# Hybrid trunk: modulation products moved from VectorE and GpSimd to TensorE column tiles

## What was changed

The products of modulation run on TensorE: silu(c)[k], broadcast to 32 columns, is the stationary operand, and 512 columns of weights stream through each of four column tiles that write one bank (`pb[2]`). A block is a pass A (shift and scale, eight units of 1 MB) and a pass B (gate, four units of 1 MB), each begun by a product that adds the bias. Ahead of the mixer of layer 0 only its pass A is done; the other 40 units are distributed over the projection units of the two mixers by the table `ADA_SLOTS`, with the first block of layer 1 in the mixer of layer 0. ScalarE copies each finished pass to SBUF. GpSimd only issues the loads, of 1 MB each. The projections rotate over two banks instead of three. The gate rows of the mixer are broadcast between the sixth and the seventh projection unit, those of the experts are taken by VectorE after the residual add. The small constants and the silu are reordered on ScalarE's queue. The layer loops of all engines are written out.

```diff
-W_BANKS = 3
+W_BANKS = 2
-ADA_STEPS = 3 * KD
-ADA_BUFS = 3
+ADA_PASSES = [(0, 0, "A"), (0, 0, "B")]
+for _l in range(L):
+    ADA_PASSES += [(_l, 1, "A"), (_l, 1, "B")] + ([(_l + 1, 0, "A"), (_l + 1, 0, "B")] if _l + 1 < L else [])
+ADA_UNITS = [(n, k) for n, (_, _, part) in enumerate(ADA_PASSES) for k in range(0, KD, 1 if part == "A" else 2)]
+ADA_BUFS = 2
+ADA_START = KD
+ADA_SLOTS = {0: (1, 1, 1, 1, 1, 1, 1, 2, 2, 1, 1, 2, 1, 2, 2, 2, 1, 1, 1, 2, 1, 0, 0),
+             1: (0, 1, 1, 1, 1, 1, 1, 1, 1, 0, 1, 0, 1, 0, 1, 0, 1, 0, 0, 0, 0, 0, 0)}
...
@@ sync
-            ada_l0 = a["ada_w"][0].rearrange("(p k) (g c) -> g p k c", p=P, g=6)
-            for part in range(3):
-                if part == 2:
-                    sp.wait_ge(ada_sum, KD)
-                for k in range(0, KD, 2):
-                    sp.dma_start(ada_first[:, part % 2, k:k + 2, :], ada_l0[part, :, k:k + 2, :]).then_inc(first_in[part], 16)
-            with sp.Fori(0, L) as l:
+            ada_l0 = a["ada_w"][0].rearrange("(p k) c -> p k c", p=P)
+            for k in range(KD):
+                sp.dma_start(ada_first[:, k, :], ada_l0[:, k, 0:2 * D]).then_inc(first_in[k], 16)
+            for l in range(L):
...
@@ scalar
+            def ada_copy(u):
+                n = ADA_UNITS[u][0]
+                l, i, part = ADA_PASSES[n]
+                act.wait_ge(ada_used, u + 1)
+                A((ada_ffn if i else ada_mix)[:, "AB".index(part), :], pb[2][:, :], ACT.Copy).then_inc(ada_rows, 1)
...
+                for i in range(2):
+                    ada_copies(l, W_LX + i)
                 act.wait_ge(S["y_gated"], 2)
                 for i in range(4):
...
@@ gpsimd
+            def ada_load(u):
+                n, k = ADA_UNITS[u]
+                l, i, part = ADA_PASSES[n]
+                buf, c = (u - ADA_START) % ADA_BUFS, 3 * D * i
+                if u - ADA_START >= ADA_BUFS:
+                    pool.wait_ge(ada_used, u - ADA_BUFS + 1)
+                if part == "A":
+                    pool.dma_start(ada_w[:, buf, :], w[l, :, k, c:c + 2 * D]).then_inc(ada_full[buf], 16)
+                else:
+                    pool.dma_start(ada_w[:, buf, :].rearrange("p (k c) -> p k c", k=2),
+                                   w[l, :, k:k + 2, c + 2 * D:c + 3 * D]).then_inc(ada_full[buf], 16)
...
@@ vector
-            for v in range(ADA_STEPS):
-                part, k = divmod(v, KD)
-                if k == 0:
-                    dve.wait_ge(first_in[part], 64)
-                V.scalar_tensor_tensor(ada_acc[:, part, :], ada_first[:, part % 2, k, :], cact[:, k:k + 1],
-                                       ada_acc[:, part, :], ALU.mult, ALU.add).then_inc(ada_sum, 1)
-                dve.wait_ge(ada_sum, v + 1)
...
                     own(V.tensor_tensor(x[:, t, cols], x[:, t, cols], tmp[:, :], ALU.add), S["x_mid"], i + 1)
+                dve.wait_ge(ada_gate, 2 * l + 2)
+                for i in range(2):
+                    own(V.tensor_copy(gates[:, 512 * i:512 * i + 512], pb[6 + i][:, :]), S["gates_f"], i + 1)
...
@@ tensor
-            def ada(l, i, cols_bank, row_banks):
-                pe.wait_ge(ada_sum, ADA_STEPS * (2 * l + i + 1))
-                for c in range(2 * KD):
-                    ins = M(cols_bank[:, c:c + 1], ada_acc[:, c // KD, c % KD::KD], ones[:, 0:1], start=True, stop=True)
+            def ada_unit(u):
+                n, k = ADA_UNITS[u]
+                l, i, part = ADA_PASSES[n]
+                b = "AB".index(part)
+                if k == 0:
+                    pe.wait_ge(bias_in[b], 16 * (n // 2 + 1))
+                    if n:
+                        pe.wait_ge(ada_rows, n)
+                    M(pb[2][:, :], spread[:, :], ada_bias[:, b, :], start=True, stop=False, skip_group_check=True)
+                if u < ADA_START:
+                    pe.wait_ge(first_in[k], 16)
+                    w = ada_first[:, k, :]
+                else:
+                    buf = (u - ADA_START) % ADA_BUFS
+                    pe.wait_ge(ada_full[buf], 16 * ((u - ADA_START) // ADA_BUFS + 1))
+                    w = ada_w[:, buf, :]
+                for g in range(4):
+                    kk = k if part == "A" else k + g // 2
+                    ins = M(pb[2][32 * g:32 * g + 32, :], cact[:, kk:kk + 1].broadcast_to([P, 32]), w[:, 512 * g:512 * g + 512],
+                            start=False, stop=ada_ends(u), skip_group_check=True)
+                ins.then_inc(ada_used, 1)
+
+            def ada_cols(src, bank):
+                for kk in range(KD):
+                    for half in range(2):
+                        ins = M(bank[64 * half:64 * half + 64, 2 * kk:2 * kk + 2], src[:, 0, kk::KD], sel4[:, half::2],
+                                start=True, stop=True)
                 ins.then_inc(S["ada_cols"], 1)
+
+            def ada_gates(src, row_banks):
                 for half in range(2):
-                    ins = M(row_banks[half][:, :], ones[:, :], ada_acc[:, 2, 512 * half:512 * half + 512],
+                    ins = M(row_banks[half][:, :], sel2[:, half:half + 1].broadcast_to([P, P]), src[:, 1, :],
                             start=True, stop=True)
...
@@ project
                 ins.then_inc(pe_unit, 1)
+                for v in ada_units(l, i):
+                    ada_unit(v)
...
-            with pe.Fori(0, L) as l:
+            pe.wait_ge(silu_c, 1)
+            for u in range(ADA_START):
+                ada_unit(u)
+            for l in range(L):
...
                 for i in range(W_HQ + 2):
                     project(l, i)
+                    if i == W_DT - 1:
+                        pe.wait_ge(ada_rows, [n + 1 for n, p in enumerate(ADA_PASSES) if p == (l, 0, "B")][0])
+                        ada_gates(ada_mix, pb[6:8])
...
                 project_out(6)
-                ada(l, 1, pb[5], (pb[6], pb[7]))
+                ada_cols(ada_ffn, pb[5])
+                ada_gates(ada_ffn, pb[6:8])
                 project_out(7)
```

More of the change, by code:

```diff
@@ L98, with ada_units, ada_ends @@
 N_PE = used(U_MOE + 2)
-ADA_STEPS = 3 * KD
-ADA_BUFS = 3
+ADA_PASSES = [(0, 0, "A"), (0, 0, "B")]
[6 more added lines that the diff above has]
+             1: (0, 1, 1, 1, 1, 1, 1, 1, 1, 0, 1, 0, 1, 0, 1, 0, 1, 0, 0, 0, 0, 0, 0)}
+def ada_units(l, slot):
+    first = ADA_START + sum(sum(ADA_SLOTS[q]) for q in range(l)) + sum(ADA_SLOTS[l][:slot])
+    return range(first, first + ADA_SLOTS[l][slot])
+def ada_ends(u):
+    return u + 1 == len(ADA_UNITS) or ADA_UNITS[u + 1][0] != ADA_UNITS[u][0]
+assert sum(sum(s) for s in ADA_SLOTS.values()) == len(ADA_UNITS) - ADA_START
 def slot_of(u):
@@ L158, in build @@
         rbias = pnow[:, P - E:P]
-        ada_w = sb("ada_w", [ADA_BUFS, D])
-        ada_acc = sb("ada_acc", [3, D])
-        gates = sb("gates", [2, D])
+        ada_w = sb("ada_w", [ADA_BUFS, 2048])
+        ada_bias = sb("ada_bias", [2, 512])
+        ada_mix = sb("ada_mix", [2, 512])
+        spread = sb("spread", [P])
+        sel4 = sb("sel4", [4])
+        sel2 = sb("sel2", [2])
+        gates = sb("gates", [D])
         modc = sb("modc", [2, 2, KD])
@@ L176, in build @@
         start = ExitStack()
-        ada_first = sb("ada_first", [2, KD, D], stack=start)
+        ada_first = sb("ada_first", [KD, 2 * D], stack=start)
         start.close()
@@ L203, in build @@
         tmp = sb("tmp", [512], stack=mix)
+        ada_ffn = sb("ada_ffn", [2, 512], stack=mix)
         sqj = yT[:, :, :].rearrange("p (i k) t -> p i (k t)", k=4)
@@ L257, in build @@
         ada_full = [sem(f"ada_full{i}") for i in range(ADA_BUFS)]
[L258 to L263, removed]
+        first_in = [sem(f"first_in{i}") for i in range(KD)]
+        bias_zero = sem("bias_zero")
+        bias_in = [sem(f"bias_in{i}") for i in range(2)]
+        ada_used = sem("ada_used")
+        ada_rows = sem("ada_rows")
+        ada_gate = sem("ada_gate")
+        x_in = sem("x_in")
+        c_in = sem("c_in")
+        masks_in = sem("masks_in")
         params_in = sem("params_in")
@@ L422, in _ @@
             A = nc.scalar.activation
[L423 to L431, removed]
+            act.dma_start(craw[:, :], a["c"].rearrange("b (p k) -> (b p) k", p=P)).then_inc(c_in, 16)
+            act.dma_start(x[:, :, :], a["x"].rearrange("b (t p) d -> p (b t) d", p=P)).then_inc(x_in, 16)
+            cuts = [(ident, P), (tri, P), (neg, P), (ones, P), (lt8, 64), (iota, EXTRA), (spread, P), (sel4, 4), (sel2, 2)]
+            at = 0
+            for t, n in cuts:
+                act.dma_start(t[:, :], a["consts"][:, at:at + n]).then_inc(const_in, 16)
+                at += n
             def small_params(l):
@@ L496, in _, with ada_copies @@
                 small_params(l)
+            act.dma_start(masks[:, :, :], a["masks"].rearrange("p (l t) -> p l t", l=LEVELS)).then_inc(masks_in, 16)
+            act.wait_ge(c_in, 16)
+            A(cact[:, :], craw[:, :], ACT.Silu).then_inc(silu_c, 1)
             act.wait_ge(eps_ready, 1)
-            with act.Fori(0, L) as l:
```

(114 more changed lines are left out.)

## The computation

```python
c_act = jax.nn.silu(c)
for l in range(DEPTH):                       # 2
    mod = c_act @ ada_w[l] + ada_b[l]        # (1, 6144)
    sh_m, sc_m, g_m, sh_f, sc_f, g_f = jnp.split(mod, N_ADA, axis=-1)
    h = modulate(rms_norm(x, norm_mix_w[l]), sh_m, sc_m)   # h * (1 + scale) + shift
    mix = hybrid_mixer(h, w_in[l], ...)      # 1024 -> 5648, SSD, HGRN2, RG-LRU, 2048 -> 1024
    x = x + g_m[:, None, :] * mix
    h = modulate(rms_norm(x, norm_ffn_w[l]), sh_f, sc_f)
    ffn = moe_ffn(h, ...)                    # 64 experts, top 8, and one shared
    x = x + g_f[:, None, :] * ffn
return rms_norm(x, final_norm_w)
```

## Baseline

| what | value |
| --- | --- |
| median of three runs (lowest to highest) | 1966.5 us (1965.88 to 1967.95) |
| the profiled execution's own time | 1967.94 us |
| its span | 1965.7 us |
| busy: PE, DVE, POOL, ACT | 89%, 32%, 23%, 20% |
| DMA packets | 553.50 MB, mean 282 GB/s |

### Profiler output for the unedited kernel

How to read it: one execution, slowest core, us unless ns; L and a number is a source line. 1 busy time by engine, 2 the same in 40 slices (tenths; PEclk the granted TensorE clock), 3 DMA queues, 4 the chain that set the end, 5 groups by cost and what they waited for, 6 DMA issues and landing times.

```text
span 1965.7 us, 24316 instructions
## 1 busy us (share of the span) xinstructions
PE 1758.1 (89%) x8434; PEld 1044.3 (53%) x8435; DVE 637.1 (32%) x1155; ACT 385.3 (20%) x687; POOL 457.8 (23%) x377
## 2 busy tenths in 40 slices
PE   0799988789888999999989999787999999999996
PEld 0688865454344444444458888445444444444443
DVE  4553384332321111111135516734221112121112
ACT  1024151011111111111120423401111111111111
POOL 0199900006995000000005994000001000000000
PEclk9999989789999999999989999897999999999998
DMA  8576620329999999999975764112699999999995
GB/s 307 184 238 189 207 95 22 109 90 368 409 409 406 385 394 385 397 377 399 383 257 183 228 188 150 43 44 90 221 387 402 383 393 388 396 388 395 384 391 198
DMA packets 189491, 553.50 MB, mean 282 GB/s; under 512 B 20025, under 2 KB 66017, under 8 KB 189409
## 3 DMA queue, kind: packets, MB, share of 16 engines
q1 hardware_dynamic: 172752, 510.84, 69.1%
q0 software_dynamic: 10496, 37.80, 5.7%
q10 hardware_dynamic: 6160, 3.80, 0.6%
HBM read 551.33 MB, written 1.05 MB: 281 GB/s over the span
## 4 chain that ended last, share of the span: by engine, by line
PE 60%; DMA 24%; DVE 8%; SPq 3%; issue 2%; ACT 2%; ACTq 0%; DVEq 0%
DMA ring<-in_exp_up 22%; PE pb L1365 18%; PE pb L1332 9%; PE pb L1425 5%; PE pb L1326 5%; PE pb L1577 4%; PE pb L1376 3%; PE pb L1436 3%; SPq L347 2%; PE pb L1285 2%; PE pb L1346 1%; SPq L348 1%; DVE ada_acc L861 1%; DMA x<-in_x 1%; PE pb L1412 1%
## 5 line engine op out<-in xcount | busy, mean ns | idle before, releaser
L1365 PE MATMUL pb<-ring,xe 128*64 128x512 f32 x2176 | 498.0, 604 | 51.9 <-DMA ring<-in_exp_up 51.8
L1365 PEld LDWEIGHTS pb<-ring,xe 128*64 128x64 f32 x2176 | 150.2, 138 | 341.4 <-issue 258.3
L1425 PE MATMUL pb<-ring,hidT 128*64 128x512 f32 x1088 | 248.5, 598 | 0.0
L1332 PE MATMUL pb<-hT,ring 128*128 128x256 f32 x1024 | 228.6, 385 | 5.6 <-DVE pcol L880 5.6
L1332 PEld LDWEIGHTS pb<-hT,ring 128*128 128x128 f32 x1024 | 197.0, 193 | 34.1 <-issue 7.0
L700 POOL TENSOR_SCALAR ada_w<-ada_w,cact 128x1024 f32<-128x1024 f32 x72 | 205.7, 2857 | 3.2
L820 DVE SCALAR_TENSOR_TENSOR h<-sg,wslot,pb 128x256 f32<-128x256 f32 x68 | 32.7, 481 | 470.4 <-ACT sg L469 445.5
L706 POOL TENSOR_TENSOR ada_acc<-ada_acc,ada_w 128x1024 f32<-128x1024 f32 x72 | 170.7, 2371 | 8.8 <-DMA ada_acc<-in_ada_b 3.0
L685 POOL MEMSET ada_acc<- 128x3072 f32 x4 | 10.6, 2656 | 638.7 <-issue 638.3
L849 DVE TENSOR_TENSOR ylo<-pb,yhi 128x512 fp32r<-128x512 f32 x136 | 94.1, 692 | 193.1 <-ACT yhi L493 193.1
L1376 PE MATMUL pb<-pick,xthi 128*128 128x256 f32 x576 | 147.2, 294 | 1.7 <-issue 1.7
(11 more groups left out here) (298 smaller groups left out, 1700.0 us busy)
## 6 DMA issues: line engine op xcount, KB each, us to landing
ring<-in_exp_gate SPq DMA_DIRECT2D x272, 512.0 KB, 7.9
ring<-in_exp_up SPq DMA_DIRECT2D x272, 512.0 KB, 9.5
ring<-in_exp_down SPq DMA_DIRECT2D x136, 1024.0 KB, 8.2
ring<-in_w_in SPq DMA_DIRECT2D x44, 1024.0 KB, 6.9
ada_w<-in_ada_w POOLq DMA_DIRECT2D x72, 512.0 KB, 5.1
ring<-in_w_out SPq DMA_DIRECT2D x16, 1024.0 KB, 4.9
ada_first<-in_ada_w SPq DMA_DIRECT2D x12, 1024.0 KB, 12.5
ring<-in_sh_gate SPq DMA_DIRECT2D x4, 512.0 KB, 3.9
```

The lines of the kernel that those rows point to most:

```text
L1332: ins = M(bank[:, T * c:T * c + T], w, hT[:, k, :], start=k == 0, stop=k == KD - 1)
L1365: ins = M(pb[4][rows, :], xe[:, q // 2, kk, cols], weights(2 * half + side, 2)[:, :, k, :], start=kk == 0, stop=kk == KD - 1)
L1425: ins = M(pb[6 + half][rows, :], hidT[:, 0, P * hc + ROOM * side:P * hc + ROOM * side + ROOM], ring[:, 4 + side, c:c + 512], start=hc == 0 ...
```

## A guess before measuring

TensorE was taken to bound both mixers until about 250 us, loads and TensorE together the MoE stages. With 67 us saved and 72 us added, the forecast was 1972 us, range 1946 to 1994 us.

## Timing with the edit

Run time went up by 1.4%.

| kernel | median | lowest to highest |
| --- | --- | --- |
| before | 1966.19 us | 1962.08 to 1967.95 |
| after | 1995.96 us | 1992.88 to 1997.75 |

The ratio is 1.0139, with a 95% interval of 1.0114 to 1.0163: slower by 1.4%. The median lies 2 us above the upper end of the predicted range; the ratio, on the 1966.5 us of the kernel before that the forecast started from, gives 1993.8 us, just inside it. Beside later runs on another chip the kernel after was measured once more: 1989.84 us against 1969.16 us, ratio 1.0113 (1.0075 to 1.0150).

A forecast was written before the change was run, and what follows sets the result against it.

The forecast's parts named there:

- The side: Whole kernel: slower than before, chance 0.50, against faster 0.33 and within 0.2% 0.17.
- What it adds in the mixers: Both mixers: products 41 us, bias products 6 us, gate rows 7 us, waits for bank and copy 18 us; 72 us added.
- what it saves: Start 32 us, modulation weights gone from layer 0's experts 24 us, shorter column step with layer boundary 11 us; 67 us saved.
- the modulation products: Both mixers, on TensorE: 40 units of eight half products add 41 us, with seven bias products 6 us more.
- the gate rows: Among the projections of the mixers: 3.6 us, standing there twice, add 7 us.
- Four column tiles overlap: Modulation products on TensorE: 0.11 us per half product instead of 0.22 us in two tiles; a unit 0.9 to 1.1 us.
- Overlap by twos only: Modulation products: if tiles overlap only in twos, the kernel takes over 2000 us; no separate chance given.
- The wait for the bank: Late projections wait for the convolution with two banks: about 7 us a layer, about 4 more in layer 0, 18 us.
- the other side of the prediction: Rival: four tiles overlap wholly and later TensorE gaps swallow the bank wait, giving 1948 us; chance of faster 0.33.
- The shorter step between shift and scale and the end of the mixer: Turning shift and scale into columns in two tiles halves a 7.4 us step; with the layer boundary, 11 us saved.
- the start: Before the first projection: products run as weights land, last at 33 us, projection at 45 us instead of 76.78; 32 us saved.
- the experts of layer 0: First pair to last down product: 12 MB of modulation weights move from there to a mixer; 24 us saved.

## Looking back

### Why the prediction was right or wrong

The side was right, slower, and so were the reasons in the mixers. The size lies at the edge: the forecast was 1972 us with a range of 1946 to 1994 us, and the measured median, 1995.96 us, is 2 us above it, while the ratio of 1.0139 on 1966.5 us gives 1993.8 us, just inside. Between the two profiles the change costs 30 us where 5 were forecast. What it adds in the mixers was forecast at 72 us and measured at 72.6; what it saves was forecast at 67 us and measured at 45.1, and the last stage grew by 2.8 us. Two terms of what it saves were sized too large.

**The main cause of the slower time** is that the modulation products went to the one engine that limits the first part of each mixer. TensorE was busy there for 163.9 of 164.3 us before. A unit is 1 MB of modulation weights, multiplied in four products; 40 of them stand in the mixers. The change adds 52.0 us to these parts (36.5 in layer 0, with 27 of the units, 15.5 in layer 1), and the new products with their bias and gate rows take 53 us by the trace. Running the 40 units twice, the second time with zeros, lengthened the same parts by 35.3 us for 39 units, 0.90 us each, so next to nothing of them hides. The forecast was 54 us: 41 for the units, 6 for the bias, 7 for the gate rows. The first two were 43.0 and 7.2 us, and the gate rows only 4.0, 2.0 us each where each had taken 3.6 us ahead of the change (in one case at a granted clock of 0.50).

**Four column tiles overlap.** The forecast took 0.11 us for each of eight half products, 0.9 to 1.1 us a unit. Measured: 0.99 us between projections, 0.86 us behind another unit; a single product of 512 columns over the whole array takes 0.86 us too. The Trainium skill, "TensorE: Matmul & The Clock Gate", in its part on packing small matmuls, has products in different tiles of the array run at the same time, with a speedup of 2.38 for three column tiles; the trace agrees that they overlap and shows more, 4 times 0.86 us of work in 0.99 us, a factor of 3.5 for four tiles. Overlap by twos only, which the prediction put above 2000 us, did not come about.

**The wait for the bank** was forecast at 7 us a layer, with 4 more in layer 0 for the copy ahead of ScalarE's squares, 18 us in all. Measured: from the last SSD product to the reciprocal of the RG-LRU branch the layers are 12.1 and 8.5 us longer, 20.6 us. With three banks in turn again for the last two projections 16.2 us of that were gone, and with the last unit moved away as well all of it, 1 us of it only moved to the part before. Later gaps of TensorE do not swallow this wait, as the other side of the prediction had it: with the bank order alone put right the two mixers were 13.8 us shorter. This step held, mechanism and size.

**The shorter step between shift and scale and the end of the mixer** was sized at half of 7.4 us. It took 2.0 us. From VectorE's reciprocal to the first pair the two mixers are 9.3 us shorter, and the boundary between the layers gave 5.4 us: 14.7 us, where 11 were forecast for these together.

**The step that failed first: the start**, "the last at 33 us and the projection at 45 us: 32 us". Measured: products done at 50.8 us, first projection at 61.0 us, 15.8 us saved. The weights were there by 33 us, as forecast (all eight loads were issued by 5.0 us and landed within 27.8 us of it). But the change also moved the silu behind 34 loads of small parameters in ScalarE's program. The prediction has no term for their issue, which took 0.4 us each in the kernel before. Here the last two constants took 8.77 us to be issued, and the silu ran at 40.1 us instead of 23.6 us. Why these issues slowed is open: SyncE's and GpSimd's loads were in line, but so were nine earlier loads on ScalarE's own queue, and no run separates the two. With the silu first it ran at 10.1 us and the projection came at 52.9 us: half of the missing 16 us. What is left lies with the other small loads: the products then waited for the last of the nine constants until 31.05 us and VectorE for the small parameters until 44.6 us. The constants had landed 4.2 to 10.7 us after their issue in the kernel before, where SyncE had 8 MB in line and then waited, and took 17.5 to 28.3 us in the kernel after, where SyncE issued its ring loads from 5.1 us on behind the 8 MB and GpSimd added 2 MB. There 1 MB of x also stood ahead of the constants on their own queue; with x behind them they still took up to 25.4 us. The Trainium skill, "DMA: Bandwidth & Descriptors", in its section on queues and rings, says that each DMA engine goes round the queues that have work, a packet at a time; the traces agree in so far as the small loads on their own queue did come through, but slowly. No run here changed the ring loads alone.

**The second: the experts of layer 0**, forecast at 24 us for 12 MB that are no longer loaded there. From the first pair to the last down product they took 556.9 us instead of 571.5: 14.6 us. The change does not take out all 12 MB: GpSimd loads the first two units of layer 1's mixer, 2 MB, as soon as it is free, at 577 us, among the pairs. The prediction moved all 12 MB and did not ask when the first of them are issued. With these two held back until layer 0 had ended, the stage to the next projection was 13 us shorter, and a pause of TensorE of 5.8 us right behind them was gone, with the slow products after it: together an estimated 6 to 9 us for the 2 MB. What the remaining 10 MB are worth stays uncertain, as the same stage took 565.7 to 575.6 us in six profiles with the same early loads in it, and no run separates the loads from GpSimd's arithmetic, which went with them.

The last stage grew by 2.8 us, for which nothing in the change accounts; repeats of the same kernel move it by as much.

What remains is a balance: with the bank order, the silu and the last unit set right the kernel took 1964.45 us, 0.9982 of the kernel before (0.9955 to 1.0009). The work moved from idle engines to TensorE costs what the start, the experts and the shorter steps give back, and the three placements cost the 1.4%.

### What to carry to other kernels

Work moved to the engine that is busy for the whole stretch is paid in full, however well it packs; put it where that engine waits, or count it at its full time. When a bank is taken out of a rotation, look for the place where its neighbour is emptied late: the average slack says nothing, one long chain behind one unit decides. And what stands in an engine's program behind a row of loads waits for their issue, which is far from constant when many loads are in line (0.4 us or 4 us each here).

### What the runs showed of the hardware

At the start of the kernel after, TensorE's first products after 40 us without any ran at half of their later speed, at a granted clock that the profile gives as 1.00. The windows (columns as above) hold 18 and 52 records:

```profile
42.40:45.50 3.10, 3.10 (x18) 0.80 (x20) 0.94 (x3) 1.59 (x3) 0.00 (x0) 1.00 1.05 362
45.50:51.00 5.50, 5.32 (x52) 1.32 (x44) 0.18 (x2) 0.10 (x1) 0.00 (x0) 1.00 1.10 349
```

By the starts of their weight loads, four records took 0.86 us until 45.5 us and 0.43 us from then on. That is the ratio of the two clock levels of 2.4 and 1.2 GHz, but the granted clock of these rows doesn't show it, so at the very start of a trace that column isn't to be trusted alone.

Issuing loads from ScalarE took 0.3 to 0.7 us each as a rule, and 8.77 us for two loads of at most 2 KB when nine loads of the same queue and the large loads of two other queues were in line. Which of the two held them is not shown; in the kernels before and after alike the first nine issues of that queue took 0.4 to 0.7 us each.

One pause of TensorE among the experts cost more than its length: after 5.84 us without work for want of a load, 16 products took 5.36 us instead of 3.65 us, at a granted clock of 0.50 until about 594 us.
